# GpSimd multiplies the stationary one-hot rows by the gate weights, in all blocks but the first

## The chip, the cores and the metric

One Trainium2 chip; the program runs on 8 cores at once, each with 2048 of the 16384 tokens. The time is that of the slowest core, in device microseconds. Each core has a tensor engine (PE; weight loads PEld), VectorE (DVE), ScalarE (ACT), GpSimd (POOL) and the queue engine SyncE (SP).

## What is computed

A decoder block: a token mixer, then a channel mixer (PEER) that takes, for each token and each of 8 heads, the 16 best of 128 x 128 single-neuron experts and adds their gated outputs. Only the second part matters here:

```python
s1 = einsum('thk,nk->thn', qp[:, :, 0], sub_k1); v1, i1 = top_k(s1, 16)   # the same for s2
top_s, pos = top_k(v1[..., :, None] + v2[..., None, :], 16)               # 16 of 256 candidates
gates = softmax(top_s)
act = gelu(einsum('td,ted->te', xb, expert_u[eb]), approximate=False) * wb
out = einsum('te,ted->td', act, expert_v[eb])
```

The kernel does not gather. It computes all 16384 experts densely and multiplies by a gate matrix that is zero where an expert was not chosen.

## The kernel before, in words

The last phase, `phase_peer`, takes 256 tokens at a time: 8 blocks T = 0..7, and in each block 128 steps i1, one for each value of the first half of the expert index (128 experts). One step k = 128 T + i1 is:

- PE, `up` (line 1416): 8 matmuls, hidden states times a tile of the U matrix, into one bank. It waits for the U tile (`d_utg`, loaded by SP for two steps at a time, three buffers).
- ACT: gelu of that bank into `d_gl` (line 1572), four buffers.
- DVE: `d_ga` = `d_gl` times the gates of this step out of `arena` (line 1803), five buffers.
- PE, `down` (line 1433): 4 matmuls `d_ga` times the V tile, added up over the block in four banks. It runs three steps late: the PE queue has up(k), down(k-3), up(k+1), down(k-2) and so on. Four of them form one unit of the profile, "x4".

Beside this, during block T the gate matrices of block T+1 are made. For one token the gate matrix (128 x 128) is the sum over its 128 choices of w * onehot(i2) * onehot(i1), so it is one matmul (line 1400) whose stationary side has the rows onehot(i2) times w (`d_ohB`) and whose moving side has the rows onehot(i1) (`d_ohA`). DVE makes both for 8 tokens at once (`one_hots`, one call for each step with i1 % 4 < 3): part 0, at i1 % 4 == 0, compares to get `d_ohB` (line 1746); part 1, one step later, multiplies `d_ohB` in place by the weights `d_WT` (line 1750); part 2 compares to get `d_ohA` (line 1752). `d_ohA` and `d_ohB` have three buffers. PE uses a pair of them (`gates`, two groups of four matmuls) five or more steps after part 2; ACT copies each group of gates from PSUM into `arena` (line 1527).

Also beside it DVE routes later tokens, n = 3..15, one n in each half block (64 steps; `route_part(n, j)` with j = i1 % 64, for j < 56): j = 0..31 search the scores (MAX8, FIND_INDEX8, MATCH_REPLACE8; lines 1603 to 1610), j = 32 adds pairs, j = 33..40 choose among them, j = 43..54 look up the indices (`look`, only tensor-tensor operations of up to 1024 columns, lines 1668 to 1695), j = 55 makes the weights. DVE runs all this in the order written: the `d_ga` of a step, then its part of `one_hots`, then its part of `route_part`. In block 7 no one-hot rows are made and nothing is routed.

At the start of block T, DVE drains the four banks of block T-1 (`drain`, line 1765), and GpSimd adds the residual rows (`d_x`, line 1822: 128 x 1024 f32, twice in a block). That is all that GpSimd does in this phase. ACT takes squares of them at steps 40 and 42 and roots at step 44 of the block, DVE scales them at steps 50 and 51, and SP stores them.

The order is written by hand and held by counting semaphores: `v_oh` counts finished pairs of one-hot buffers, `p_G` groups of gate matmuls, `v_ga` finished `d_ga`, `s_dve` the operations of DVE on whose result DVE itself waits (`me.step`, `me.wait`).

Of the kernel before, what the change touches and what calls it, by code (L numbers as in the profile page):

```python
# [11 lines left out]
ALU = mybir.AluOpType  # L12
# [4 lines left out]
NT = NTOK // 128  # L17
# [67 lines left out]
def build_nc():  # L85
# [27 lines left out]
    out = nc.dram_tensor("out", [NTOK, D], F32, kind="ExternalOutput").ap()  # L113
# [6 lines left out]
    with ExitStack() as st:  # L120
# [5 lines left out]
        def bk(i):  # L126
            return banks[i][:]
# [31 lines left out]
        def convert(e, groups):  # L159

            for i in groups:
                if i >= NCV:
                    e.wait_ge(s_cu[i % NCV], 16 * (i // NCV))
                    e.wait_ge(s_cv[i % NCV], 16 * (i // NCV))
                e.dma_start(out=UTs[i], in_=put[i]).then_inc(s_cu[i % NCV], 16)  # L165
                e.dma_start(out=Vbs[i], in_=pv[i]).then_inc(s_cv[i % NCV], 16)
# [989 lines left out]
        def phase_peer():  # L1156
# [4 lines left out]
            def ta(n, cols, d=F32, parts=128):  # L1161
                return ps.enter_context(nc.sbuf_tensor("d_" + n, [parts, cols], d))

            def sem(n):
                return ps.enter_context(nc.semaphore("d_" + n))
# [4 lines left out]
            OB = 8  # L1170
            NOB = TT // OB
            NTT = NTOK // TT
# [10 lines left out]
            ohB = [ta("ohB%d" % i, OB * 128, BF16) for i in range(3)]  # L1183
            iorep = ta("iorep", OB * 128, BF16)
            gl = [ta("gl%d" % i, TT, BF16) for i in range(NGL)]
            ga = [ta("ga%d" % i, TT, BF16) for i in range(NGA)]
# [27 lines left out]
            WT, I1T, I2T = [ta(n, 512, BF16) for n in ("WT", "I1T", "I2T")]  # L1214
# [16 lines left out]
            s_k, s_x1, s_out, s_dve, s_act = sem("s_k"), sem("s_x1"), sem("s_out"), sem("s_dve"), sem("s_act")  # L1231
            (p_fold, p_sc, p_rt, p_G, p_U, p_V) = [sem("p_" + n) for n in ("fold", "sc", "rt", "G", "U", "V")]
            (a_fold, a_sc, a_wg, a_rt, a_G, a_gelu, a_rs) = [sem("a_" + n) for n in ("fold", "sc", "wg", "rt", "G", "gelu", "rs")]
            (v_fold, v_top, v_sub, v_sel, v_oh, v_ga, v_dr, v_o) = [sem("v_" + n) for n in ("fold", "top", "sub", "sel", "oh", "ga", "dr", "o")]
            g_x2 = sem("g_x2")

            def group_step(gi):

# [11 lines left out]
            with nc.Block() as block:  # L1250
# [95 lines left out]
                def _(e):  # L1346
# [38 lines left out]
                    def gates(B, gi, tt):  # L1385

                        gc = B * 64 + gi
                        o = gc // 2
                        if tt == 0:
                            if gi % 2 == 0:  # L1390
                                e.wait_ge(v_oh, o + 1)
                            if gc >= 2:
                                e.wait_ge(a_G, gc - 1)
                            if gi % 2:

                                turned = {0: 2 if gi < 32 else 3}.get(B, 2 * B + (1 if gi < 25 else 2 if gi < 57 else 3))
                                e.wait_ge(a_rt, min(turned, NT))
                        tl = (gi % 2) * 4 + tt
                        ob = ohB[o % 3][:].rearrange("p (i t) -> p i t", t=OB)
                        mm = e.matmul(bk(6 + gi % 2)[:, tt * 128:(tt + 1) * 128], lhsT=ob[:, :, tl], rhs=ohA[o % 3][:, tl * 128:(tl + 1) * 128], start=True, stop=True)  # L1400
                        if tt == 3:
                            mm.then_inc(p_G, 1)
# [50 lines left out]
                    for gi in range(32):  # L1453
                        for tt in range(4):
                            gates(0, gi, tt)
                        if gi % 2 == 0 or gi >= 24:
                            s = gi // 2 if gi < 24 else gi - 12
                            scores(11 + s // 4, s % 4)
                    turn(2)
                    for gi in range(32, 64):  # L1460
                        for tt in range(4):
                            gates(0, gi, tt)
                    for T in range(NTT):
                        for i1 in range(NE):
                            k = T * NE + i1
                            up(T, i1)
                            gs = groups_at(T, i1)
                            for part in range(4):
                                if k >= LAG:
                                    down(k - LAG, part)  # L1470
                                for i, (B, gi) in enumerate(gs):
                                    if len(gs) == 1:
                                        gates(B, gi, part)
                                    elif part // 2 == i:
                                        gates(B, gi, 2 * (part % 2))
                                        gates(B, gi, 2 * (part % 2) + 1)
                            n = 2 * T + i1 // 64 + AHEAD
                            if i1 % 64 == 58 and n < NT:
                                turn(n)
# [5 lines left out]
                def _(e):  # L1485
                    me = Own(e, s_act)
# [20 lines left out]
                    def turned(n):  # L1507

                        e.wait_ge(p_rt, n + 1)
                        if n >= 4:  # L1510
                            e.wait_ge(v_oh, 16 * (n - 3))
                        for which, dst in enumerate((WT, I1T, I2T)):
                            cp = e.copy(out=dst[:, (n % 4) * 128:(n % 4 + 1) * 128], in_=bk(7)[:, which * 128:(which + 1) * 128])
                        cp.then_inc(a_rt, 1)
# [33 lines left out]
                    soft(0)  # L1548
                    copy_scores(5)
                    turned(0)  # L1550
                    for q in range(6, 9):
                        copy_scores(q)
                    soft(1)
                    copy_scores(9)
                    turned(1)
                    copy_scores(10)
                    for gi in range(32):
                        copy_gates(0, gi)
                        s = gi // 2 if gi < 24 else gi - 12
                        if (gi % 2 == 0 or gi >= 24) and s % 4 == 3:  # L1560
                            copy_scores(11 + s // 4)
                    soft(2)
                    turned(2)
                    for gi in range(32, 64):
                        copy_gates(0, gi)
                    for T in range(NTT):
                        for i1 in range(NE):
# [7 lines left out]
                            n = 2 * T + i1 // 64 + AHEAD  # L1575
# [13 lines left out]
                def _(e):  # L1589
                    me = Own(e, s_dve)  # L1590
                    mark = {}
# [143 lines left out]
                    def one_hots(B, o, part):  # L1735
                        og = B * NOB + o
                        n = 2 * B + o // 16
                        tk = (n % 4) * 128 + (o % 16) * OB
                        ob = ohB[og % 3][:].rearrange("p (i t) -> p i t", t=OB)
                        io = iorep[:].rearrange("p (i t) -> p i t", t=OB)  # L1740
                        if part == 0:
                            if o % 16 == 0:
                                e.wait_ge(a_rt, n + 1)
                            if og >= 3:
                                e.wait_ge(p_G, 2 * og - 4)
                            me.step(e.tensor_tensor(out=ob, in0=io, in1=I2T[:, tk:tk + OB].unsqueeze(1).to_broadcast([128, 128, OB]), op=ALU.is_equal))  # L1746
                            mark["ob"] = me.n
                        elif part == 1:
                            e.wait_ge(s_dve, mark["ob"])
                            e.tensor_tensor(out=ob, in0=ob, in1=WT[:, tk:tk + OB].unsqueeze(1).to_broadcast([128, 128, OB]), op=ALU.mult)  # L1750
                        else:
                            e.tensor_tensor(out=ohA[og % 3][:].rearrange("p (t i) -> p t i", t=OB), in0=iotab[:].unsqueeze(1).to_broadcast([128, OB, 128]),  # L1752
                                            in1=I1T[:, tk:tk + OB].unsqueeze(2).to_broadcast([128, OB, 128]), op=ALU.is_equal).then_inc(v_oh, 1)

# [27 lines left out]
                    for o in range(16):  # L1782
                        for part in range(3):
                            one_hots(0, o, part)
                    route(2)
                    for o in range(16, NOB):
                        for part in range(3):
                            one_hots(0, o, part)
                    e.wait_ge(s_k, 32)
                    for T in range(NTT):  # L1790
                        for i1 in range(NE):
# [14 lines left out]
                            n = 2 * T + i1 // 64 + AHEAD  # L1806
# [9 lines left out]
                @block.gpsimd  # L1816
                def _(e):
                    convert(e, range(CV2, NE))
                    for n in range(NT):
                        e.wait_ge(s_x1, 32 * (n // 2 + 1))  # L1820
                        e.wait_ge(v_dr, 2 * (n + 1))
                        e.tensor_tensor(out=x2[n % 2][:], in0=x2[n % 2][:], in1=x1l[n % 2][:], op=ALU.add).then_inc(g_x2, 1)  # L1822
            ps.close()

        phase_prefix()
        phase_own()
        phase_peer()
    return nc

# [58 lines left out]
```

## Time and profile before

| | |
|---|---|
| time, median of 3 runs | 3290.03 us (3288.28 to 3292.3) |
| profiled execution: time, span of its slowest core (core 2) | 3317.24 us, 3315.6 us |
| spans of the eight cores | 3292.3 to 3315.6 us |
| busy in the span: PE, PEld, DVE, ACT, POOL | 79%, 55%, 60%, 34%, 11% |
| granted clock of PE, mean | 0.906 |
| the block loop, first up to last down | 1314 to 3299 us |

Times are microseconds from the start of the span of core 2, which all the rows below are of. The span has three phases: the first two (up to about 900 us) and the beginning of the third (score matmuls, first routing, gates of block 0) are not touched by the change; the block loop is the last 60%. A row of the profile gives the line, engine and operation, the tiles written and read (buffer numbers left out), their shape, the count, the time busy, the mean of one in ns, and after the bar how long the engine sat idle before them and on what.

### The profile page before, as it was taken

How to read it: one execution, taken by the hardware profiler on the slowest of the kernel's cores; microseconds unless marked ns; L12 is line 12 of the kernel's file. 1: busy time of each engine (PE TensorE's matmuls, PEld its weight loads, DVE VectorE, ACT ScalarE, POOL GpSimd, SP SyncE). 2: the span in 40 equal slices, each digit the busy share in tenths (PEclk: the TensorE clock that was granted, in tenths of full speed). 3: DMA queues.
4: the chain of work that ended last, by engine and by line, in shares of the span. 5: the costliest groups of instructions: out<-in, count | busy, mean ns of one | idle time of the engine just before them, and what ended most of it. 6: DMA issues, size and time to landing. Idle time of an engine off the chain costs nothing.

```text
span 3315.6 us, 63348 instructions; the slowest of 8 cores (3292.3 to 3315.6 us)
## 1 busy us (share of the span) xinstructions
PE 2623.3 (79%) x18388; PEld 1813.5 (55%) x18388; DVE 1981.6 (60%) x6701; ACT 1140.8 (34%) x2414; POOL 372.1 (11%) x476
## 2 busy tenths in 40 slices
PE   3878187741223573999999999999999999999998
PEld 2656043320221232776776767767767667667665
DVE  5754254431005388877877877877877877854211
ACT  3654164330000132333433334334334334333222
POOL 1334144432111000000000000000000000000000
PEclk9989598875656785999999999999999999999999
DMA  8995777558999641988998899999899898889997
GB/s 258 272 234 101 111 139 156 116 126 134 139 139 116 151 140 51 291 287 278 289 295 279 281 292 290 284 295 292 280 295 293 277 300 279 272 274 287 289 300 238
DMA packets 351089, 764.32 MB, mean 231 GB/s; under 512 B 42754, under 2 KB 43924, under 8 KB 344996
## 3 DMA queue, kind: packets, MB, share of 16 engines
q1 hardware_dynamic: 342564, 693.13, 66.5%
q0 software_dynamic: 8192, 67.13, 16.2%
q8 instruction: 163, 2.67, 0.3%
q14 instruction: 170, 1.39, 0.2%
HBM read 792.66 MB, written 101.71 MB: 270 GB/s over the span
## 4 chain that ended last, share of the span: by engine, by line
PE 49%; DMA 7%; DVE 7%; SPq 7%; issue 3%; another core or an unknown queue 2%; ACT 0%; DVEq 0%; POOLq 0%; POOL 0%; ACTq 0%
PE ps L1416 22%; PE ps L1433 22%; DMA d_utg<-UTs 6%; SPq L1281 6%; PE ps L1400 3%; DVE d_ohA L1752 1%; PE ps L1370 1%; DVE d_tr L1668 1%; DMA arena<-wqT 1%; PE ps L1360 1%; DVE d_ohB L1750 1%; DVE d_ga L1803 1%; DVE d_ohB L1746 0%; SPq L1256 0%
## 5 line engine op out<-in xcount | busy, mean ns | idle before, releaser
L1433 PE MATMUL ps<-d_vg,d_ga 128*128 128x512 bf16 x4096 | 1134.4, 380 | 35.5 <-DVE d_ga L1803 28.0
L1416 PE MATMUL ps<-d_h2tt,d_utg 128*128 128x256 bf16 x8192 | 1068.9, 274 | 33.2 <-DMA d_utg<-UTs 30.9
L1416 PEld LDWEIGHTS ps<-d_h2tt,d_utg 128*128 128x128 bf16 x8192 | 784.6, 98 | 279.4 <-issue 48.2
L1572 ACT ACTIVATE d_gl<-ps 128x256 bf16<-128x256 f32 x1024 | 393.4, 384 | 929.1 <-PE ps L1416 909.1
L1803 DVE TENSOR_TENSOR d_ga<-d_gl,arena 128x256 bf16<-128x256 bf16 x1024 | 302.2, 295 | 510.6 <-ACT d_gl L1572 491.8
L1433 PEld LDWEIGHTS ps<-d_vg,d_ga 128*128 128x128 bf16 x4096 | 400.4, 98 | 299.5 <-issue 54.0
L1400 PE MATMUL ps<-d_ohA,d_ohB 128*128 128x128 bf16 x2048 | 417.5, 226 | 24.4 <-DVE d_ohA L1752 23.7
L1527 ACT CAST arena<-ps 128x512 bf16<-128x512 f32 x512 | 297.7, 587 | 357.4 <-PE ps L1400 328.5
L1752 DVE TENSOR_TENSOR d_ohA<-iotab,d_I1T 128x1024 bf16<-128x1024 bf16 x256 | 311.9, 1218 | 0.4
L1400 PEld LDWEIGHTS ps<-d_ohA,d_ohB 128*128 128x128 bf16 x2048 | 282.1, 146 | 43.6 <-issue 31.8
L1822 POOL TENSOR_TENSOR d_x<-d_x,d_x1l 128x1024 f32<-128x1024 f32 x16 | 40.7, 2560 | 2190.1 <-DVE d_x L1765 2190.1
L1370 PE MATMUL ps<-arena,d_h2r 128*128 128x512 bf16 x512 | 124.3, 401 | 89.3 <-DMA d_h2r<-h2s 89.3
L1750 DVE TENSOR_TENSOR d_ohB<-d_ohB,d_WT 128x1024 bf16<-128x1024 bf16 x256 | 188.3, 736 | 3.3
L1360 PE MATMUL ps<-d_kT,arena 128*128 128x128 f32 x256 | 49.0, 379 | 176.2 <-DMA arena<-wqT 176.2
L1746 DVE TENSOR_TENSOR d_ohB<-d_iorep,d_I2T 128x1024 bf16<-128x1024 bf16 x256 | 175.2, 684 | 5.3 <-PE ps L1400 4.6
L1360 PEld LDWEIGHTS ps<-d_kT,arena 128*128 128x128 f32 x256 | 47.7, 292 | 177.6 <-issue 177.6
L1370 PEld LDWEIGHTS ps<-arena,d_h2r 128*128 128x128 bf16 x512 | 51.4, 103 | 152.5 <-issue 103.7
L1778 DVE CAST arena<-ps 128x512 bf16<-128x512 f32 x16 | 11.1, 692 | 185.5 <-PE ps L1360 185.5
L165 POOL DMA_DIRECT2D UTs<-put x128 | 65.0, 508 | 262.7 <-DMA Vbs<-pv 237.3
L445 DVE SCALAR_TENSOR_TENSOR f_ttj<-f_ada,f_crep 128x1024 bf16<-128x1024 f32 x48 | 63.4, 1322 | 28.9 <-DMA f_ada<-ada_wT 27.9
L765 PE MATMUL ps<-o_hT,arena 128*128 128x512 bf16 x320 | 80.5, 403 | 0.0
L996 DVE TENSOR_TENSOR o_x1t<-ps,gate 128x512 f32<-128x512 f32 x32 | 22.1, 692 | 92.5 <-PE ps L751 92.5
(234 smaller groups left out, 2780.4 us busy)
## 6 DMA issues: line engine op xcount, KB each, us to landing
d_utg<-UTs SPq DMA_DIRECT2D x512, 512.0 KB, 5.8
d_vg<-Vbs SPq DMA_DIRECT2D x512, 512.0 KB, 5.2
UTs<-put POOLq DMA_DIRECT2D x128, 256.0 KB, 21.8
Vbs<-pv POOLq DMA_DIRECT2D x128, 256.0 KB, 24.6
f_ada<-ada_wT SPq DMA_DIRECT2D x48, 512.0 KB, 9.8
f_xt<-x_pre SPq DMA_DIRECT2D x24, 1024.0 KB, 10.6
scs<-d_x SPq DMA_DIRECT2D x52, 256.0 KB, 2.7
d_ssb<-scs SPq DMA_DIRECT2D x13, 1024.0 KB, 7.4
```

Source lines behind the costliest of these rows:

```text
L1281: e.dma_start(out=hv[:, :, sub * 128:(sub + 1) * 128], in_=h2s[T * 2 + sub].rearrange("p (c t) -> p c t", c=8)).then_inc(s_h2[T % 2], 16)
L1360: mm = e.matmul(bk(g % 4)[:, c4 * 128:(c4 + 1) * 128], lhsT=wqs[j % NSTG][:, c * 128:(c + 1) * 128], rhs=kT[:, (j % 2) * 128:(j % 2 + 1) * ...
L1370: mm = e.matmul(bk(b4), lhsT=h2r[q % 3][:, c * 128:(c + 1) * 128], rhs=Ws[:, c, b4 * 512:(b4 + 1) * 512], start=(c == 0), stop=(c == 7))
L1400: mm = e.matmul(bk(6 + gi % 2)[:, tt * 128:(tt + 1) * 128], lhsT=ob[:, :, tl], rhs=ohA[o % 3][:, tl * 128:(tl + 1) * 128], start=True, sto ...
L1416: mm = e.matmul(bk(4 + k % 2)[:, 0:TT], lhsT=uv[:, k % GRP, c8, :], rhs=h2v[:, c8, :], start=(c8 == 0), stop=(c8 == 7))
L1433: mm = e.matmul(bk(part), lhsT=ga[k % NGA][:, th * 128:(th + 1) * 128], rhs=vv_[:, k % GRP, dh * 512:(dh + 1) * 512], start=(i1 == 0), sto ...
L1527: e.copy(out=dst, in_=bk(6 + gi % 2).rearrange("p (t c a) -> p c a t", t=4, a=8)).then_inc(a_G, 1)
L1572: e.activation(out=gl[k % NGL][:], in_=bk(4 + k % 2)[:, 0:TT], func=AF.Gelu).then_inc(a_gelu, 1)
L1746: me.step(e.tensor_tensor(out=ob, in0=io, in1=I2T[:, tk:tk + OB].unsqueeze(1).to_broadcast([128, 128, OB]), op=ALU.is_equal))
L1750: e.tensor_tensor(out=ob, in0=ob, in1=WT[:, tk:tk + OB].unsqueeze(1).to_broadcast([128, 128, OB]), op=ALU.mult)
L1752: e.tensor_tensor(out=ohA[og % 3][:].rearrange("p (t i) -> p t i", t=OB), in0=iotab[:].unsqueeze(1).to_broadcast([128, OB, 128]), in1=I1T[ ...
L1803: e.tensor_tensor(out=ga[k % NGA][:].rearrange("p (b u) -> p b u", u=16), in0=gl[k % NGL][:].rearrange("p (b u) -> p b u", u=16), in1=gk, ...
```

## The change

Before, part 1 of `one_hots` on DVE multiplied `d_ohB` by the weights for every block. Now it does so only for block 0. For blocks 1 to 7 GpSimd does the same multiply, in place, as soon as part 0 has signalled on the new semaphore `v_ob`, and signals on `g_oa`, on which PE waits ahead of the matmuls (beside `v_oh`) and ACT ahead of overwriting `d_WT`. Part 0 of these blocks no longer counts in `s_dve`. GpSimd's two residual adds of a block now stand in its queue behind the fourth and sixth multiply of the block (steps 12 and 20), where they stood alone; those of the last two blocks come after all multiplies.

```diff
--- before.py
+++ after.py
@@ -1231,8 +1231,8 @@
             s_k, s_x1, s_out, s_dve, s_act = sem("s_k"), sem("s_x1"), sem("s_out"), sem("s_dve"), sem("s_act")
             (p_fold, p_sc, p_rt, p_G, p_U, p_V) = [sem("p_" + n) for n in ("fold", "sc", "rt", "G", "U", "V")]
             (a_fold, a_sc, a_wg, a_rt, a_G, a_gelu, a_rs) = [sem("a_" + n) for n in ("fold", "sc", "wg", "rt", "G", "gelu", "rs")]
-            (v_fold, v_top, v_sub, v_sel, v_oh, v_ga, v_dr, v_o) = [sem("v_" + n) for n in ("fold", "top", "sub", "sel", "oh", "ga", "dr", "o")]
-            g_x2 = sem("g_x2")
+            (v_ob, v_fold, v_top, v_sub, v_sel, v_oh, v_ga, v_dr, v_o) = [sem("v_" + n) for n in ("ob", "fold", "top", "sub", "sel", "oh", "ga", "dr", "o")]
+            g_x2, g_oa = sem("g_x2"), sem("g_oa")
 
             def group_step(gi):
 
@@ -1389,6 +1389,8 @@
                         if tt == 0:
                             if gi % 2 == 0:
                                 e.wait_ge(v_oh, o + 1)
+                                if B:
+                                    e.wait_ge(g_oa, o - NOB + 1)
                             if gc >= 2:
                                 e.wait_ge(a_G, gc - 1)
                             if gi % 2:
@@ -1509,6 +1511,8 @@
                         e.wait_ge(p_rt, n + 1)
                         if n >= 4:
                             e.wait_ge(v_oh, 16 * (n - 3))
+                            if n >= 6:
+                                e.wait_ge(g_oa, 16 * (n - 3) - NOB)
                         for which, dst in enumerate((WT, I1T, I2T)):
                             cp = e.copy(out=dst[:, (n % 4) * 128:(n % 4 + 1) * 128], in_=bk(7)[:, which * 128:(which + 1) * 128])
                         cp.then_inc(a_rt, 1)
@@ -1743,12 +1747,17 @@
                                 e.wait_ge(a_rt, n + 1)
                             if og >= 3:
                                 e.wait_ge(p_G, 2 * og - 4)
-                            me.step(e.tensor_tensor(out=ob, in0=io, in1=I2T[:, tk:tk + OB].unsqueeze(1).to_broadcast([128, 128, OB]), op=ALU.is_equal))
-                            mark["ob"] = me.n
-                        elif part == 1:
+                            op = e.tensor_tensor(out=ob, in0=io, in1=I2T[:, tk:tk + OB].unsqueeze(1).to_broadcast([128, 128, OB]), op=ALU.is_equal)
+                            if B:
+
+                                op.then_inc(v_ob, 1)
+                            else:
+                                me.step(op)
+                                mark["ob"] = me.n
+                        elif part == 1 and B == 0:
                             e.wait_ge(s_dve, mark["ob"])
                             e.tensor_tensor(out=ob, in0=ob, in1=WT[:, tk:tk + OB].unsqueeze(1).to_broadcast([128, 128, OB]), op=ALU.mult)
-                        else:
+                        elif part == 2:
                             e.tensor_tensor(out=ohA[og % 3][:].rearrange("p (t i) -> p t i", t=OB), in0=iotab[:].unsqueeze(1).to_broadcast([128, OB, 128]),
                                             in1=I1T[:, tk:tk + OB].unsqueeze(2).to_broadcast([128, OB, 128]), op=ALU.is_equal).then_inc(v_oh, 1)
 
@@ -1816,10 +1825,24 @@
                 @block.gpsimd
                 def _(e):
                     convert(e, range(CV2, NE))
-                    for n in range(NT):
+                    def residual(n):
                         e.wait_ge(s_x1, 32 * (n // 2 + 1))
                         e.wait_ge(v_dr, 2 * (n + 1))
                         e.tensor_tensor(out=x2[n % 2][:], in0=x2[n % 2][:], in1=x1l[n % 2][:], op=ALU.add).then_inc(g_x2, 1)
+
+                    for B in range(1, NTT):
+                        for o in range(NOB):
+
+                            og = B * NOB + o
+                            n = 2 * B + o // 16
+                            tk = (n % 4) * 128 + (o % 16) * OB
+                            ob = ohB[og % 3][:].rearrange("p (i t) -> p i t", t=OB)
+                            e.wait_ge(v_ob, og - NOB + 1)
+                            e.tensor_tensor(out=ob, in0=ob, in1=WT[:, tk:tk + OB].unsqueeze(1).to_broadcast([128, 128, OB]), op=ALU.mult).then_inc(g_oa, 1)
+                            if B > 1 and o in (3, 5):
+                                residual(2 * B - 4 + (o - 3) // 2)
+                    for n in range(NT - 4, NT):
+                        residual(n)
             ps.close()
 
         phase_prefix()
```

## Rows read from the trace of the kernel before

**Rows 1.** The page: busy time of PE, share of the span, instructions.

```profile
PE 2623.3 (79%) x18388; PEld 1813.5 (55%) x18388; DVE 1981.6 (60%) x6701; ACT 1140.8 (34%) x2414; POOL 372.1 (11%) x476
```

**Rows 2.** The page's costliest groups: the four operations of DVE in question.

```profile
L1803 DVE TENSOR_TENSOR d_ga<-d_gl,arena 128x256 bf16<-128x256 bf16 x1024 | 302.2, 295 | 510.6 <-ACT d_gl L1572 491.8
...
L1752 DVE TENSOR_TENSOR d_ohA<-iotab,d_I1T 128x1024 bf16<-128x1024 bf16 x256 | 311.9, 1218 | 0.4
...
L1750 DVE TENSOR_TENSOR d_ohB<-d_ohB,d_WT 128x1024 bf16<-128x1024 bf16 x256 | 188.3, 736 | 3.3
...
L1746 DVE TENSOR_TENSOR d_ohB<-d_iorep,d_I2T 128x1024 bf16<-128x1024 bf16 x256 | 175.2, 684 | 5.3 <-PE ps L1400 4.6
```

**Rows 3.** Busy time of block 3 by engine, and the waits of the loop (us, times, longest).

```profile
2068.00:2318.00 250.00, 242.00 (x1805) 177.00 (x1803) 197.86 (x718) 95.59 (x210) 5.22 (x2) 0.99 0.92 290
...
PE ps L1416 <- DMA d_utg<-UTs: 30.9, 29, 3.4
PE ps L1433 <- DVE d_ga L1803: 28.0, 30, 1.8
```

**Rows 4.** Groups on GpSimd: duration min/median/max ns, or busy and mean ns.

```profile
L1822 POOL TENSOR_TENSOR d_x<-d_x,d_x1l x16: 2342/2396/2865, 1566.0 to 3303.5; 128x1024 f32<-128x1024 f32 x16
...
L580 POOL CAST arena<-f_wst 128x1032 bf16<-128x1032 f32 x16 | 17.8, 1113 | 0.0
L582 POOL TENSOR_SCALAR arena<-f_wst,f_gngc 128x1024 bf16<-128x1024 f32 x4 | 11.4, 2856 | 0.1
```

**Rows 5.** Timeline, DVE and POOL at a block's start (start, duration, engine).

```profile
1816.35 0.69 DVE L1746 TENSOR_TENSOR d_ohB<-d_iorep,d_I2T 128x1024 bf16<-128x1024 bf16 x1
...
1817.35 1.27 DVE L1765 TENSOR_TENSOR d_x<-ps,gate 128x512 f32<-128x512 f32 x2
1818.54 0.86 DVE L1803 TENSOR_TENSOR d_ga<-d_gl,arena 128x256 bf16<-128x256 bf16 x1
1819.32 2.83 DVE L1750 TENSOR_TENSOR d_ohB<-d_ohB,d_WT 128x1024 bf16<-128x1024 bf16 x1
...
1816.38 5.22 POOL L1822 TENSOR_TENSOR d_x<-d_x,d_x1l 128x1024 f32<-128x1024 f32 x2 [245.16 <-DVE d_x L1765]
```

**Rows 6.** Timeline of DVE, one round of four steps of the search.

```profile
1457.33 0.29 DVE L1803 TENSOR_TENSOR d_ga<-d_gl,arena 128x256 bf16<-128x256 bf16 x1
...
1461.24 0.68 DVE L1746 TENSOR_TENSOR d_ohB<-d_iorep,d_I2T 128x1024 bf16<-128x1024 bf16 x1
1461.84 0.48 DVE L1603 MAX8 d_vv<-d_ssb 128x8 f32<-128x128 f32 x2
1462.77 0.29 DVE L1803 TENSOR_TENSOR d_ga<-d_gl,arena 128x256 bf16<-128x256 bf16 x1 [0.45 <-ACT d_gl L1572]
...
1464.73 0.29 DVE L1803 TENSOR_TENSOR d_ga<-d_gl,arena 128x256 bf16<-128x256 bf16 x1
```

**Rows 7.** Timeline, look of a second half: steps 109, 117, 119 on DVE, then PE.

```profile
2277.88 0.29 DVE L1803 TENSOR_TENSOR d_ga<-d_gl,arena 128x256 bf16<-128x256 bf16 x1 [0.84 <-ACT d_gl L1572]
...
2295.69 0.29 DVE L1803 TENSOR_TENSOR d_ga<-d_gl,arena 128x256 bf16<-128x256 bf16 x1
...
2299.86 0.29 DVE L1803 TENSOR_TENSOR d_ga<-d_gl,arena 128x256 bf16<-128x256 bf16 x1
...
2297.17 1.03 PE L1433 MATMUL ps<-d_vg,d_ga 128*128 128x512 bf16 x4
...
2300.87 1.03 PE L1433 MATMUL ps<-d_vg,d_ga 128*128 128x512 bf16 x4
```

**Rows 8.** Timeline, look of a first half: PE, then DVE at step 45.

```profile
2168.93 1.02 PE L1433 MATMUL ps<-d_vg,d_ga 128*128 128x512 bf16 x4 [0.60 <-DVE d_ga L1803]
...
2172.49 0.38 PE L1433 MATMUL ps<-d_vg,d_ga 128*128 128x512 bf16 x1 [1.66 <-DVE d_ga L1803]
...
2153.87 0.29 DVE L1803 TENSOR_TENSOR d_ga<-d_gl,arena 128x256 bf16<-128x256 bf16 x1 [1.32 <-ACT d_gl L1572]
```

**Rows 9.** Timeline of PE at a block's start, behind two waits, and later.

```profile
2322.26 1.91 PE L1416 MATMUL ps<-d_h2tt,d_utg 128*128 128x256 bf16 x8
...
2327.50 1.04 PE L1416 MATMUL ps<-d_h2tt,d_utg 128*128 128x256 bf16 x8
```

## The prediction

> **What bounds the kernel now.** I read the page's busy shares first: PE is busy 79% of the whole span [rows 1], but the change lives only in the block loop, so I then took the busy time of one block. There PE is busy 242.0 of 250 us and DVE 197.9; GpSimd works 5.2 us and is otherwise free [rows 3]. The loop is bound by PE. DVE has 52 us of air in a block on average, but an average hides where it lies, so I read what PE waits for in the loop: 30.9 us for U tiles and 28.0 us, in 30 waits, for the `d_ga` that DVE makes [rows 3]. The second is the most that a lighter DVE can give back. The timelines say where these waits fall: at the block starts, and in the look of the first half block, where PE waits 0.60 and 1.66 us [rows 8]. In the look DVE runs without a pause; in the search it pauses every few steps [rows 6].
>
> **What is removed.** 224 multiplies on DVE (32 for each of 7 blocks). One lasts 684 ns like its neighbour, the compare [rows 2]; from its start to the next operation's start such an operation takes 0.60 us (1461.24 to 1461.84) [rows 6]. So DVE issues 224 x 0.60 = 134 us less. On the path this is worth only what PE waits for DVE.
>
> **What is added.** 224 multiplies of 128 x 1024 bf16 on GpSimd. The trace has no bf16 tensor-tensor operation there. The nearest row is the residual add: also two inputs, 1024 columns, but f32, 2342 ns at the least and 2396 in the median. Bounds: 1.1 us, from the cast of 1032 columns with one input, and 2.9 us, from the multiply with a scalar per partition; a time well above that can't be excluded, as the weights are read with a repeated stride [rows 4]. I take 2.35 us, the row with the same number of inputs and columns, taking it that columns and not bytes set the time. 32 of them are 75 us in a block of 250, so GpSimd itself is far from being the bound, and its result is wanted only five or more steps (over 9 us) after it starts: the new waits of PE and ACT cost nothing, except where GpSimd starts late.
>
> **What it does to DVE.** This is the term that decides, and the trace shows it already, at each block's start [rows 5]. While GpSimd's two adds run (1816.38 to 1821.60), the drains of DVE (`d_x`, one operand in PSUM, one in SBUF) take their usual 0.65 us each. But `d_ga`, two operands in SBUF, takes 0.86 instead of 0.29 us, and the multiply of line 1750, also two operands in SBUF, takes 2.83 instead of 0.68: it stood still for 2.15 us, until GpSimd was done. In the same way the first add (2865 ns, the maximum) was 0.52 us longer than the others, as it began during a compare of DVE. So an operation of either engine that reads two SBUF operands holds the other off for its whole length, about 2.2 us for an add of 2.35. This is what the Trainium skill says in "SBUF — State Buffer", section "SBUF: two separate sides": the pair of ports that VectorE and GpSimd share is an exclusive lock, held for a whole instruction, against VectorE operations with two SBUF inputs; the trace agrees, with 2.15 us. Almost all that DVE does in the loop, but MAX8, FIND_INDEX8, MATCH_REPLACE8, casts and drains, has two SBUF inputs. So each move takes 0.60 us off DVE and blocks it for up to 2.2 us.
>
> **Where the block is hidden: the search and the choosing.** Four steps take 7.40 us there (1457.33 to 1464.73) [rows 6]. DVE's starts-to-starts in them sum to 5.52 us (in the round shown: four `d_ga` at 0.20, compares 0.60 and 1.13, multiply 0.60, MAX8 0.80, find and replace 1.59). After the change: 5.52 - 0.60 = 4.92, plus a block of 2.2 of which two MAX8 (0.40) lie under it: 6.7 of 7.4 us. The `d_ga` that follows the compare comes 1.4 us late (GpSimd ends at 1464.2, the row has 1462.77), and the lag is gone by the next round. PE takes a `d_ga` three steps after its up, so this costs nothing. Here the move is free while the block is under 7.40 - 4.52 = 2.9 us.
>
> **Where it is not: the look.** There the compares stand between tensor-tensor operations, so the whole 2.2 us falls on DVE. Three multiplies fall into each look (j = 44, 48, 52). In a second half: the first is partly taken by the 0.84 us for which DVE waited for the gelu [rows 7]; with some 0.4 us of lag brought along from the round before (my estimate: a block of 2.2 over a find of 0.7 us, less the multiply and the little air there), it leaves +0.4 + 2.2 - 0.84 = 1.8, less the 0.60 of the removed multiply: 1.2. The second adds 2.2 - 0.6: 2.8. The third adds 2.2 ahead of the `d_ga` of step 117 (5.0) and leaves 4.4 for step 119. What slack is there? `d_ga` of 117 ends at 2295.98 and its down starts at 2297.17: 1.2 us; that of 119 ends at 2300.15 and its down starts at 2300.87: 0.7 us [rows 7]. PE is late by 5.0 - 1.2 = 3.8 us. In a first half the gelu is later (idle 1.32 us at step 45), so the three come to 0.3, 1.9 and 4.1 at step 53, but PE waits there already [rows 8] and has no slack: 3.8 to 4.1. With 13 looks in the loop (two each in blocks 0 to 5, one in block 6): 13 x 3.85 = 50 us.
>
> **The smaller terms.** (a) Behind waits of 0.98 and 0.89 us at a block's start PE ran an up at half its clock, 1.91 us instead of 1.04 [rows 9], that is at 1.2 instead of 2.4 GHz. A look will now have waits of 2 to 4 us. What is slow while DVE is late costs nothing; what lasts beyond costs 0 to 2 us a look, I take 0.5: +6 us. (b) At the block's start the residual adds no longer stop DVE; the first multiply does. That gives back 0.3 us in each of 7: -2. The adds come at steps 12 and 20, where each stops DVE for 2.2 us more, inside the search; they end some 20 steps ahead of ACT's squares. (c) While PE waits, the loads of U run ahead, and some of the 30.9 us of waits for them [rows 3] goes: -4. (d) `me.wait` no longer waits for the compare: 0.1 us per round, in the look only, -0.3 us a look in the best case, taken as nothing, since GpSimd must wait for a running operation of DVE as well. Sum: +50 + 6 - 2 - 4 = +50 us on the profiled 3317.24. That execution was 27 us above the median; its cores span 3292 to 3316 us, so the excess is mostly core 2's own, and nothing in the sum depends on it: I add the same 50 to the median, 3290 + 50 = 3340 us.
>
> **The rivals.**
> 1. *Faster: DVE is relieved and PE's waits go.* If the bf16 multiply holds DVE for less than about 0.8 us (two packed elements in a read, say), the look gets lighter: at 0.6 it is even. PE gets back the first halves' 2.3 us x 6 and 0.3 x 7 of the block starts: 3290 - 16 = 3274. For it: nothing in the trace; the f32 row is 2.35 and the cheapest one-input pass 1.1 [rows 4]. Chance 0.05.
> 2. *No change: a block of about 1.1 us.* The look gains 0.5 us per multiply: 1.5 less the idle of the gelu, 0 to 1 us a look; 3290 to 3303. It stands on the cast's row. Chance 0.08, half of it within 0.2%.
> 3. *The whole loop becomes DVE's.* If the block is over 2.9 us, rounds of the search no longer fit. At 3.5 us: 0.6 us x 10 rounds, and 3 x 2.9 = 8.7 less 0.7 in the look, some 13 us a half block, 13 halves: 3460. For it: the 2.9 us of the row with scalars, the strided weights. Chance 0.12.
> 4. The Trainium skill gives in "GPSIMD Engine Reference", section "Elementwise — side-by-side cycle accounting", 2.6 cycles an element for two inputs at 1.2 GHz: by that a multiply is an estimated 2.2 us, and the sum would be 3336. It leaves the forecast standing.
>
> **How the numbers follow.** Forecast 3340, chance 0.75; its own bounds: a block of 1.9 (3 x 0.3 us less a look: -12) and of 2.7 us with a full clock penalty (+20 and +20), 3325 to 3380. The rivals: 0.05, 0.08, 0.12. The range leaves out rival 1 and most of rival 3: 3303 to 3395. The measurement tells 0.2% (6.6 us) from nothing. Faster 0.06, same 0.05, slower 0.89.
>
> **What the profile after would show.** Right: a group of 224 multiplies on POOL of 2.2 to 2.6 us; `d_ga` on DVE with a mean well above 295 ns and a maximum over 2 us; PE's wait for `d_ga` up from 28 to some 80 us, nearly all of it in steps 48 to 58 and 112 to 122 of blocks 0 to 6; block 7 unchanged. Wrong: a POOL duration near 1.1 or above 3 us, DVE durations unchanged while GpSimd runs, or PE waiting for GpSimd at line 1400 by more than a few us.

## The result, and the profile after

The changed kernel is slower, but by much less than forecast: the ratio to before is 1.0059 (95% interval 1.0036 to 1.0081), so about +19 us where I had +50. The profiled execution spans 3281.2 to 3314.1 us over its cores. (A program on eight cores has a second, slower state; the figures here are of undisturbed executions or cores, but for the medians of all executions, 3319.98 us after and 3292.68 us before.)

The page of the changed kernel, its slowest core (core 7), the groups that answer to [rows 1, 2, 4]:

```profile
PE 2618.4 (79%) x18388; PEld 1813.5 (55%) x18388; DVE 2094.2 (63%) x6477; ACT 1141.1 (34%) x2414; POOL 798.4 (24%) x700
...
L1841 POOL TENSOR_TENSOR d_ohB<-d_ohB,d_WT 128x1024 bf16<-128x1024 bf16 x224 | 427.4, 1908 | 1535.7 <-DVE d_ohB L1750 1535.7
L1812 DVE TENSOR_TENSOR d_ga<-d_gl,arena 128x256 bf16<-128x256 bf16 x1024 | 478.3, 468 | 403.3 <-ACT d_gl L1576 381.1
...
L1761 DVE TENSOR_TENSOR d_ohA<-iotab,d_I1T 128x1024 bf16<-128x1024 bf16 x256 | 332.9, 1300 | 0.2
...
L1750 DVE TENSOR_TENSOR d_ohB<-d_iorep,d_I2T 128x1024 bf16<-128x1024 bf16 x256 | 174.9, 683 | 5.0 <-PE ps L1402 4.7
```

VectorE has 224 instructions fewer and is busy 113 us longer: `d_ga` went from 295 to 468 ns in the mean, and the time blocked counts as busy. (Line numbers have moved: 1812, 1761 and 1750 of this kernel are 1803, 1752 and 1746 of the one before.) The compare that starts each round (line 1750) kept its length of 0.68 us, since GpSimd is idle by then. The multiply on GpSimd takes 1.91 us, not 2.35.

The waits of the loop answer to [rows 3] (engine, who waited for whom: us, times, longest):

```profile
ACT d_gl L1576 <- DVE d_ga L1812: 43.7, 109, 1.4
PE ps L1418 <- DMA d_utg<-UTs: 36.3, 26, 2.8
PE ps L1435 <- DVE d_ga L1812: 30.7, 32, 1.7
```

On these cores PE waits 2.7 us more for `d_ga` than before. (The first row, ACT kept waiting by `d_ga`, stood at 19.6 us in 15 waits before. It rises nearly as much, to 36.9 us in 103 waits, in a variant below whose loop is faster than before, so this is not where the time goes.) But the sum of PE's waits hides two shifts of opposite sign. To see them I took the start of every gelu (one for each step) from the trace and averaged over the cores how long each part of the loop lasts, added up over the eight blocks:

| us, summed over the blocks | before | after | difference |
|---|---|---|---|
| block starts (steps 0 to 8) | 144.8 | 137.6 | -7.2 |
| looks (steps 44 to 62 and 108 to 126) | 572.6 | 586.6 | +14.0 |
| all else | 1257.3 | 1257.3 | 0.0 |
| loop, first to last gelu | 1974.7 | 1981.5 | +6.8 |

The search (steps 72 to 96) lasts 44.4 us in each of the blocks 0 to 5, before and after. So GpSimd's multiplies cost nothing there; each of the 13 looks is 1.1 us longer in the mean, and the block starts give 7 us back. The timeline of VectorE and GpSimd in a round of the search of the changed kernel (start, duration) shows the block in a harmless place, against [rows 6]:

```profile
1567.10 0.68 DVE L1750 TENSOR_TENSOR d_ohB<-d_iorep,d_I2T 128x1024 bf16<-128x1024 bf16 x1
1567.70 0.48 DVE L1607 MAX8 d_vv<-d_ssb 128x8 f32<-128x128 f32 x2
1568.10 1.87 DVE L1812 TENSOR_TENSOR d_ga<-d_gl,arena 128x256 bf16<-128x256 bf16 x1
...
1567.92 1.89 POOL L1841 TENSOR_TENSOR d_ohB<-d_ohB,d_WT 128x1024 bf16<-128x1024 bf16 x1 [4.94 <-DVE d_ohB L1750]
```

The two MAX8 run under the multiply at their usual length; `d_ga` takes 1.87 instead of 0.29 us: 1.58 us blocked. And a look of a second half block, which answers to [rows 7]. First the kernel before, VectorE at step 108:

```profile
2274.77 0.69 DVE L1746 TENSOR_TENSOR d_ohB<-d_iorep,d_I2T 128x1024 bf16<-128x1024 bf16 x1
2275.56 0.42 DVE L1668 TENSOR_TENSOR d_tr<-d_pr 128x512 bf16<-128x512 bf16 x1
2276.09 0.62 DVE L1668 TENSOR_TENSOR d_tr<-d_tr 128x256 bf16<-128x256 bf16 x2
```

Then the changed kernel, the same step and a later one (VectorE, then GpSimd, then PE):

```profile
2270.81 0.69 DVE L1750 TENSOR_TENSOR d_ohB<-d_iorep,d_I2T 128x1024 bf16<-128x1024 bf16 x1
2271.41 0.42 DVE L1672 TENSOR_TENSOR d_tr<-d_pr 128x512 bf16<-128x512 bf16 x1
2271.93 2.12 DVE L1672 TENSOR_TENSOR d_tr<-d_tr 128x256 bf16<-128x256 bf16 x2
...
2291.43 2.38 DVE L1696 TENSOR_TENSOR d_ge<-d_ior,d_bk_ 128x1024 bf16<-128x1024 bf16 x1
...
2271.64 1.94 POOL L1841 TENSOR_TENSOR d_ohB<-d_ohB,d_WT 128x1024 bf16<-128x1024 bf16 x1 [5.28 <-DVE d_ohB L1750]
...
2294.16 1.02 PE L1435 MATMUL ps<-d_vg,d_ga 128*128 128x512 bf16 x4 [0.35 <-DVE d_ga L1812]
```

Two things are to be seen. The pair of line 1672 takes 2.12 us instead of 0.62, so it is blocked for 1.50 us (and the single operation of line 1696, 2.38 us instead of 0.69, for 1.69). And behind the compare VectorE no longer pauses: the first tensor-tensor operation starts 0.60 us after the compare started (2270.81 to 2271.41), where it started 0.79 us after it before (2274.77 to 2275.56), and it keeps its 0.42 us, though GpSimd's multiply starts while it runs.

### The profile page after: what moved, and what is told of

Its sections match the earlier page's. It is cut to its first block, busy times and chain, and to the rows that moved or that the text cites. A ratio compares the mean times of both kernels' runs of the same rounds, so it can differ in the third digit from the quotient of the medians.

```text
span 3314.1 us, 63582 instructions; the slowest of 8 cores (3281.2 to 3314.1 us)
## 1 busy us (share of the span) xinstructions
PE 2618.4 (79%) x18388; PEld 1813.5 (55%) x18388; DVE 2094.2 (63%) x6477; ACT 1141.1 (34%) x2414; POOL 798.4 (24%) x700
## 4 chain that ended last, share of the span: by engine, by line
PE 46%; DVE 9%; SPq 7%; DMA 7%; issue 4%; another core or an unknown queue 2%; DVEq 0%; ACT 0%; POOLq 0%; POOL 0%; ACTq 0%
PE ps L1418 21%; PE ps L1435 21%; SPq L1281 6%; DMA d_utg<-UTs 6%; PE ps L1402 3%; DVE d_tr L1672 2%; DVE d_ohA L1761 2%; DVE d_ohB L1750 1%; DMA arena<-wqT 1%; PE ps L1370 1%; PE ps L1360 1%; DVE d_ga L1812 1%; DVE d_pr L1690 0%; SPq L1256 0%
## 5 line engine op out<-in xcount | busy, mean ns | idle before, releaser
L1435 PE MATMUL ps<-d_vg,d_ga 128*128 128x512 bf16 x4096 | 1133.2, 380 | 37.7 <-DVE d_ga L1812 30.7
L1418 PE MATMUL ps<-d_h2tt,d_utg 128*128 128x256 bf16 x8192 | 1067.2, 274 | 39.0 <-DMA d_utg<-UTs 36.3
L1841 POOL TENSOR_TENSOR d_ohB<-d_ohB,d_WT 128x1024 bf16<-128x1024 bf16 x224 | 427.4, 1908 | 1535.7 <-DVE d_ohB L1750 1535.7
L1812 DVE TENSOR_TENSOR d_ga<-d_gl,arena 128x256 bf16<-128x256 bf16 x1024 | 478.3, 468 | 403.3 <-ACT d_gl L1576 381.1
L1761 DVE TENSOR_TENSOR d_ohA<-iotab,d_I1T 128x1024 bf16<-128x1024 bf16 x256 | 332.9, 1300 | 0.2
L1672 DVE TENSOR_TENSOR d_tr<-d_tr 128x256 bf16<-128x256 bf16 x192 | 88.8, 462 | 20.4 <-DVE d_tr L1672 0.6
## 6 DMA issues: line engine op xcount, KB each, us to landing
UTs<-put POOLq DMA_DIRECT2D x128, 256.0 KB, 21.4
```

Source lines behind the costliest of these rows:

```text
L1418: mm = e.matmul(bk(4 + k % 2)[:, 0:TT], lhsT=uv[:, k % GRP, c8, :], rhs=h2v[:, c8, :], start=(c8 == 0), stop=(c8 == 7))
L1435: mm = e.matmul(bk(part), lhsT=ga[k % NGA][:, th * 128:(th + 1) * 128], rhs=vv_[:, k % GRP, dh * 512:(dh + 1) * 512], start=(i1 == 0), sto ...
L1672: me.step(e.tensor_tensor(out=to, in0=two[:, :, 0, :], in1=two[:, :, 1, :], op=ALU.add))
L1812: e.tensor_tensor(out=ga[k % NGA][:].rearrange("p (b u) -> p b u", u=16), in0=gl[k % NGL][:].rearrange("p (b u) -> p b u", u=16), in1=gk, ...
```

## The experiments

My theory: the lock (VectorE's operations with two SBUF inputs stand still while GpSimd multiplies) costs in the looks alone, and the rest is free. The rivals: the cost is spread (contention, new semaphores, transfers); or the gain at the block starts is that of the multiplies taken off VectorE, and not of the adds that moved with them.

**The change again** (no edit), timed with three variants on one chip.

> The changed kernel once more, timed beside three variants on one chip. In the two traces at hand the block loop (first to last gelu, mean of the 8 cores) went from 1974.7 to 1981.5 us, +6.8, while the timed runs say +0.59% (+19 us). If the loop is all of the cost, this run's loop is again some 1981 us and the ratio comes out near 1.002 to 1.004. If something outside the loop costs the rest, the loop stays at +7 and the ratio stays near 1.006.

Ratio 1.0049 (1.0024 to 1.0075). Cores 0 to 3 of its trace have a loop of 1983.8 us, looks +17.0 and starts -5.8. So the loop holds 7 to 9 us of the loss in the two traces. The spans of the timed executions, mean of the eight cores, are 3309.5 us (7 executions) against 3295.4 (13): +14. Some 5 us are thus not accounted for by one execution's loop.

**The looks' multiplies back on VectorE.**

```diff
+            KEEP = (11, 12, 13)
-                            if B:
+                            if B and o % 16 not in KEEP:
                                 op.then_inc(v_ob, 1)
...
-                        elif part == 1 and B == 0:
+                        elif part == 1 and (B == 0 or o % 16 in KEEP):
```

(GpSimd skips these, and the waits on `g_oa` count the others.)

> As the changed kernel, but the three multiplies that fall into each look (j = 44, 48, 52; o % 16 in 11, 12, 13) stay on VectorE. Theory A (the shared lock costs only in the look, where nothing else can lie under it): the looks fall back to their length before (-14 us over 13 looks) and the block starts keep their 7 us, so the loop is some 1968 us, 7 under before, ratio to before 0.997 to 0.999. Theory B (the cost is spread: contention, semaphores, transfers): a fifth of the multiplies is gone, so the loop loses about a fifth of its cost, some 1979 us, ratio 1.001 to 1.005.

Loop 1965.6 us: looks -1.0, starts -6.5 against before. That is theory A. With 182 of 224 multiplies still on GpSimd, blocking VectorE as in the changed kernel (its `d_ga` has a mean of 474 ns in the loop), all of the looks' 14 us are gone. It is the loop that tells the theories apart; the ratio, 0.9991 (0.9958 to 1.0023), lies between the two expected ranges and its interval reaches into both. The mean of the cores is 3289.9 against 3295.4 us. The groups of this kernel in the loop:

```profile
L1848 POOL TENSOR_TENSOR d_ohB<-d_ohB,d_WT 128x1024 bf16<-128x1024 bf16 x182 | 346.6, 1904 | 1600.9 <-DVE d_ohB L1756 1600.9
...
L1818 DVE TENSOR_TENSOR d_ga<-d_gl,arena 128x256 bf16<-128x256 bf16 x971 | 459.7, 474 | 351.1 <-ACT d_gl L1582 333.8 <-PE ps L1441 12.3 <-issue 0.8
```

**Only the residual adds moved**, run twice.

```diff
                         e.wait_ge(v_dr, 2 * (n + 1))
+                        if n < NT - 4:
+                            e.wait_ge(v_oh, NOB * (n // 2 + 2) + 4 + 2 * (n % 2))
```

> The kernel before, with the residual adds of GpSimd held back to the places that they have in the changed kernel (behind the one-hots of steps 12 and 20); all multiplies stay on VectorE. If the 7 us that the block starts gained come from the residual adds no longer blocking VectorE there, this run gains them alone: loop 1967 to 1970 us, ratio 0.997 to 0.999. If they come from the multiplies taken off VectorE, the starts stay at 19.4 us for steps 0 to 8 and the loop at 1975.

> The kernel before with only the residual adds moved, again, since the first time gave too few undisturbed runs for an interval. From its loop (1965 us against 1975): ratio 0.996 to 0.999. If the whole gain of the block starts were given back at other places, 1.000.

Loops 1965.2 us (cores 0, 1 and 4 to 7) and 1966.1 us, starts -7.3 and -6.1, looks within 2: the whole gain of the starts is that of the adds. It is no part of what the change is about; it came with GpSimd's queue order. In the timed runs the gain is at the edge of the noise: ratio of the second run 0.997 (0.9935 to 1.0004), an interval that just takes in 1; the mean of the cores is 3288.6 against 3296.4 us (6 and 15 executions).

**The changed kernel with the adds at the head of the block again.**

```diff
                     for B in range(1, NTT):
                         for o in range(NOB):
+                            if B > 1 and o < 2:
+                                residual(2 * B - 4 + o)
...
-                            if B > 1 and o in (3, 5):
-                                residual(2 * B - 4 + (o - 3) // 2)
```

> The changed kernel, with the residual adds back at the head of each block, ahead of the block's first multiply. If the moved adds made the gain of the block starts, steps 0 to 8 go back from 18.2 to 19.4 us or over (the first multiply now waits behind two adds): loop some 1989 to 1993 us, ratio 1.007 to 1.010. If the moved multiplies made it, nothing changes: 1981 us.

Loop 1990.7 us, starts +0.2, looks +15.9; ratio 1.0057 (1.0034 to 1.0079), lower than expected, the loop as expected. The move of the multiplies alone costs 16 us of loop; the adds' new places give 9 back. Mean of the cores 3316.2 us, +21 over before.

**Work on GpSimd that nobody waits for**: the kernel before in full, with one more operation on GpSimd behind each compare.

```diff
+                            if B > 1 and o < 2:
+                                residual(2 * B - 4 + o)
+                            e.wait_ge(s_dve, ob_mark[og])
+                            e.wait_ge(g_sc, og - NOB)
+                            e.tensor_tensor(out=scr[:].rearrange("p (i t) -> p i t", t=OB), in0=iorep[:].rearrange("p (i t) -> p i t", t=OB), in1=iotab[:, 0:OB].unsqueeze(1).to_broadcast([128, 128, OB]), op=ALU.mult).then_inc(g_sc, 1)
```

(Further down the queue these kernels differ from the one before in one more thing: the second residual add of a block stands behind the block's first new operation.) The two other variants have in place of the multiply `e.tensor_copy(out=scr[:], in_=iorep[:])`, or `e.memset(scr[:], 0.0)` with `scr` of 4096 columns.

> The kernel before in full, and beside it GpSimd does the same kind of multiply (two SBUF inputs, 1024 columns, bf16) into a buffer that nobody reads, behind the same compare of VectorE. Nothing waits for it. Theory A (lock): VectorE is blocked for 1.5 to 1.7 us by each and has its own multiply as well; in the look 3 x 1.6 less 0.7 of slack and 0.8 of idle comes to +3 to +4 us each, 13 looks, loop +40 to +55 us. Rival (new semaphores and waits of the real change are the cost): no one waits here, loop +0 to 3.

> As the idle multiply, but GpSimd copies 1024 columns instead (one SBUF input). If the lock is taken by whatever GpSimd reads, VectorE's operations with two SBUF inputs are blocked for the copy's length, about 1.1 us less 0.2: loop +15 to +30 us. If only two-input operations of GpSimd take it, loop +0 to 3.

> As the idle multiply, but GpSimd only writes (fills 4096 bf16 columns with zero). If the lock is about reads, VectorE's operations keep their lengths (d_ga 295 ns mean) and the loop stays within 3 us of before, though GpSimd is busy for a microsecond or more each time. If any work of GpSimd on SBUF blocks, d_ga's mean rises as with the copy.

| | GpSimd op, mean us | `d_ga`, mean ns in the loop | looks | starts | loop |
|---|---|---|---|---|---|
| multiply, two inputs | 1.945 | 524 | +56.9 | +7.6 | 2036.6 |
| copy, one input | 1.093 | 359 | +16.5 | -1.2 | 1988.4 |
| fill, no input | 3.511 | 307 | -0.4 | -6.3 | 1965.0 |

The groups of the filling kernel in the loop, GpSimd and VectorE:

```profile
L1835 POOL MEMSET d_scr<- 128x4096 bf16 x224 | 786.5, 3511 | 1101.2 <-DVE d_ohB L1749 1096.0 <-DVE d_vv L1606 5.2
...
L1807 DVE TENSOR_TENSOR d_ga<-d_gl,arena 128x256 bf16<-128x256 bf16 x974 | 298.3, 307 | 418.0 <-ACT d_gl L1575 402.0 <-PE ps L1436 11.0 <-issue 0.6
```

GpSimd is busy 786 us there, more than in any other run, and VectorE does not notice. Whether GpSimd reads SBUF decides, not how long it works nor any semaphore: new waits can't be the cost, since nobody waits for the multiply that costs 62 us. That loss was above what I expected (40 to 55), as the starts lose too. The filling kernel is even 10 us faster in the loop than before, where I expected no change: its starts gain 6.3, about as in the run that only moved the adds. Here just the second add of a block stands behind a fill, and so runs later; that this is what gains the 6.3 is argued and not shown. The copy's loop is just under my range. In "SBUF — State Buffer", section "SBUF: two separate sides", the Trainium skill says that VectorE operations with two SBUF inputs contend only with a GpSimd operation that reads SBUF; these three runs agree: 524 and 359 ns where it reads, 307 where it only writes.

**No multiplies in blocks 1 to 7** (the gates of these blocks are then not weighted; the waits on `g_oa` are gone too, VectorE still waits for its own compare as before, and the adds are placed as in the changed kernel).

> Leaves out the multiplies of blocks 1 to 7 altogether (the gates are then not weighted there); residual adds placed as in the changed kernel. This is the ceiling of what a VectorE free of them is worth. By my prediction's reading PE waits 28 us for d_ga, of which the looks hold 1.9 us in first halves and 0.15 in second halves: the looks gain 1.5 x 7, the block starts 7: loop 1974.7 - 17 = 1958 us, within 5. If PE's transfers wait instead (U tiles late), it gains less than 10.

Loop 1952.2 us, just under the expected 1953 to 1963: starts -7.3, looks -14.9. So a VectorE freed of the multiplies would be worth 15 us in the looks, more than the 10.5 that I had read from the waits; the other multiplies are worth nothing. The change moved 185 multiplies that were free already, and turned the 39 that cost 15 us into 39 that cost 29.

**The freed wait put back**, in the looks.

```diff
                                 one_hots(T + 1, i1 // 4, i1 % 4)
+                                if i1 % 4 == 0 and 43 <= i1 % 64 < 55:
+                                    e.wait_ge(v_ob, T * NOB + i1 // 4 + 1)
```

> The changed kernel, with VectorE again made to wait for its own compare before it goes on, at the three compares of each look (j = 44, 48, 52), as it did before. I had counted that wait at nothing. If the freed wait is worth its 0.19 us each time and GpSimd's start moves with it, the looks get 3 x 0.2 = 0.5 us longer each: loop +5 to +8 us over the changed kernel's 1981.5. If it is worth nothing since GpSimd waits for a running operation of VectorE anyway, 1981 to 1984.

Loop 2000.1 us, 18.6 above the changed kernel, 17.6 of it in the looks: 0.45 us for each of the 39 waits. Neither expectation holds. Its timeline shows why (VectorE, then GpSimd, core 1):

```profile
2294.11 0.68 DVE L1750 TENSOR_TENSOR d_ohB<-d_iorep,d_I2T 128x1024 bf16<-128x1024 bf16 x1
2294.97 2.15 DVE L1672 TENSOR_TENSOR d_tr<-d_pr 128x512 bf16<-128x512 bf16 x1 [0.17 <-DVE d_ohB L1750]
...
2294.94 1.89 POOL L1843 TENSOR_TENSOR d_ohB<-d_ohB,d_WT 128x1024 bf16<-128x1024 bf16 x1 [7.79 <-DVE d_ohB L1750]
```

VectorE and GpSimd wait for the same compare; GpSimd starts first (2294.94 against 2294.97) and VectorE is shut out at once, with its first operation undone: 2.15 us instead of 0.42, so 1.73 us blocked. In the changed kernel that operation starts 0.60 us after the start of the compare and not 0.86, is over half done when GpSimd starts, 0.23 us later, and only the next one is blocked, for 1.50 us. The two differences, 0.26 and 0.23 us, make up what a wait costs.

**A longer GpSimd**: a small add ahead of each multiply.

```diff
                             e.wait_ge(v_ob, og - NOB + 1)
+                            if og > NOB:
+                                e.wait_ge(g_oa, og - NOB)
+                            e.tensor_tensor(out=scr[:], in0=kT[:], in1=fgr[:, 0:256], op=ALU.add)
```

> The changed kernel, with GpSimd doing a small add of 256 f32 columns (two SBUF inputs, about 0.77 us, result not used) ahead of each multiply, so that it is busy for some 2.7 us each time instead of 1.9, more than the 2.35 that I had assumed. If the length of GpSimd's work in the look is what decides, as the forecast had it, each look is late by 3 x 0.6 us more: 13 x 1.8 = 23, loop some 2005 us (1998 to 2012), with the search still at 44.4 us for 24 steps. If the look had slack of another kind left, the loop stays under 1990.

Loop 2001.7 us, +20.2, of which the looks have +21.4, the search unchanged at 44.4: as expected. The small add takes 0.76 us, and add and multiply together 2.6 us in a round of the look, 0.7 more than the multiply alone. So each of the 39 costs 0.55 us more, some three quarters of what GpSimd was lengthened by.

**The kernel before again.**

> The kernel before once more, for the block loop of a second execution. The timed spans (mean of the 8 cores) put the changed kernel 14 us above, the loops of the traces 7 to 9. If one execution's loop stands for all, this one is again 1975 us within 2 and the rest of the 14 lies outside the loop; if executions differ by 5 us, no place has to be found for it.

Loop 1973.2 us, looks +0.9: the loop of an execution repeats within some 2 us. The time outside the loop, span less loop in the mean of the cores, is 1326 us in the one and 1320 in the other trace of the same kernel, and 1314 in that of the changed one. So no trace shows where the 5 us are that the timed spans hold over the loops; this stays open. Among the variants timed together the two measures agree: from the changed kernel to the one that keeps the looks' multiplies on VectorE the timed spans fall by 19.6 us and the loops by 18.2, and to the one with the adds at the head they rise by 6.7 and 6.9. The open 4 to 5 us are the distance of all three to the kernel before.

## Why the prediction was wrong, point by point

- *What bounds the kernel, and the lock.* Held. VectorE's operations with two SBUF inputs are blocked while GpSimd multiplies; MAX8 and the searches are not (nor are the drains under the adds of [rows 5]). The prediction's "whole length" did not hold: 1.50 to 1.73 us of a multiply of 1.9.
- *Free in the search and the choosing.* Held, to 0.1 us in 24 steps of the search; keeping only the looks' multiplies on VectorE took all of the looks' cost away.
- *The look, +50 us.* The step that failed, by its size: the prediction let the whole 2.2 us of each block fall on VectorE's path in the look, three times, and made it 3.85 us a look. Measured are +14.0 us over the cores' looks, 1.1 us each. The mean start of `d_ga` (cores 1 to 5 and 7, blocks 0 to 5), counted from step 100 of a second half, shows the terms:

| step | 108 | 110 | 113 | 114 | 117 | 119 |
|---|---|---|---|---|---|---|
| before | 14.79 | 21.20 | 26.71 | 28.92 | 36.13 | 40.30 |
| after | 14.72 | 20.99 | 27.90 | 29.51 | 38.10 | 41.71 |
| difference | -0.1 | -0.2 | +1.2 | +0.6 | +2.0 | +1.4 |
| forecast | +0.4 | +1.2 | +3.4 | +2.8 | +5.0 | +4.4 |

  Each multiply that falls into work of VectorE adds some 1.4 us ahead of the removed one, not 2.2; that is the block of 1.50 to 1.69 us less the pause of 0.19 behind the compare, which is gone. The first of a look costs nothing: 1.50 - 0.19 - 0.60 less the 0.84 of idle comes to -0.1. Three parts were wrong. (1) The length: 1.91 us, not the 2.35 of the f32 add. Lengthening it by 0.7 us cost the looks 21.4 us, so the 0.44 us that I had too much are an estimated 13 us; and a longer GpSimd costs three quarters of its length, where I had taken the whole. (2) The freed wait, my term (d), which I put at nothing because GpSimd must wait for a running operation too. It is worth 17.6 us in the looks: what VectorE has under way when GpSimd starts is work done and no longer blocked. GpSimd hardly waited: its multiply that started 0.19 us before that operation ended (2271.64 against 2271.83) took 1.94 us instead of 1.89. (3) The lag of 0.4 us from the round before is not there (step 108: -0.1), 5 us over 13 looks at most. Added up, 14.0 + 17.6 + 13 + 5 = 50 us. That is a sum of separate runs and estimates, not a run of all three together. (The first halves' sum also had a slip: its 0.3 leaves the lag of 0.4 out, which the second halves have.)
- *Smaller terms.* (a) The clock, +6: no such loss. The granted clock of block 3 is 0.99 as before, and the longest wait of PE for `d_ga` on the core shown is 1.7 us, not 2 to 4. (b) The block starts, -2: measured -7.2, since the moved adds free what they had blocked VectorE for there (in [rows 5] 0.57 us at `d_ga` and 2.15 at the multiply) and not only the 0.3 us that I read off one wait. (c) Transfers, -4: nothing; U waits are 36.3 us on the changed kernel's core, against 30.9.
- *The signs.* The multiplies on GpSimd last 1.91 us, under the 2.2 to 2.6 that I named, and PE's wait for `d_ga` is 30.7 us where I had some 80. The longer mean of `d_ga` came, but it came in the search too, where it costs nothing; it tells that VectorE is blocked, and not that the kernel is slower. A maximum over 2 us is no sign at all: it is 2.43 us after the change and was 2.44 before.
- *The rivals.* The second, no change from a block near 1.1 us with 0 to 1 us a look, comes nearest to what the looks did: net of the removed multiply a look costs 1.1 us. But the block is 1.5 us and not 1.1, I had tied it to the row of the one-input cast and given it 0.08, and its 3290 to 3303 us end below the +19 us that were timed (my range, from 3303 on, left them out as well). The third was far off. The fourth's estimate of 2.2 us for a multiply was measured as 1.91. The row of the mechanism was read rightly, and the price of one event of another type (f32, and with an operation of VectorE already standing at the hand-over) was carried over 39 times.

A reading that was open to me: the 2.15 us of [rows 5] were paid by an operation of VectorE that was ready from 1819.32 on, when the second add had only just begun (1816.38 + 2.86). In the look GpSimd starts behind a compare, while VectorE goes on with the next operation.

## What to carry to other kernels

Before moving an elementwise operation from VectorE to GpSimd, sort VectorE's neighbours by whether they read two SBUF operands, and place the moved work under those that don't; here 185 moves outside the looks cost nothing and gained nothing, and 39 among tensor-tensor operations cost 14 us, though VectorE was relieved by 0.6 us each. Find out first what the relief is worth where it falls, by leaving the work out: 15 us here, all of it in the places where the move can't work. And look at what else a change moves in a queue: the only gain, 7 us of loop, came from two adds a block that it put elsewhere, and is to be had alone.

## What the runs showed of the hardware that I had not expected

- A bf16 multiply of 1024 columns with two SBUF inputs takes 1.89 to 1.95 us on GpSimd, the f32 add of as many columns 2.35 to 2.4.
- It blocks VectorE for less than its length: 1.50 to 1.69 of 1.9 us where an operation of VectorE was under way as it started, 1.73 where none was.
- From the end of a compare on VectorE (2270.81 + 0.69) to the start of the GpSimd multiply that waits for it (2271.64) pass 0.14 us, and the next operation of VectorE starts 0.23 us ahead of that multiply. It goes ahead unharmed, and taking this chance from it by a wait for the compare cost 18.6 us.
- A fill on GpSimd, 3.5 us each and 786 us in all, costs VectorE nothing (`d_ga` 307 ns in the loop, against 296 before), while a copy of 1.09 us does (359 ns, +14 us of loop).
